# A hybrid mixer layer on eight cores: attention stages moved to the front, and x by tokens turned on TensorE instead of loaded

## The chip, the cores and the metric

One Trainium2 chip, all 8 cores, one launch. Each core computes 128 of the 1024 tokens, and no core waits for another. The metric is the time in device microseconds (us) of the slowest core; lower is better. The chip's TensorE has two clock levels, 1.2 and 2.4 GHz; "granted clock" in the profile is the share of the upper one.

## The reference, cut to what matters

One pre-norm layer over x (1024 tokens, 2048 channels, float32) with three parallel mixers, then a final norm:

```
h    = rmsnorm(x) * norm_g
proj = h @ w_in               # 2048 x 5120: ua, va, ga | q, k, v, gb | xc, gc
ya   = gelu(ua) * (w_s @ layernorm(gelu(va)) + b_s)      # blocks of 128 tokens
yb   = attention(q, k, v)     # 16 heads of 64, chunks of 64 tokens, window 128, sinks, relative bias
yc   = (trailing means of xc, windows 2/4/8/16, minus xc) @ w_pool * c_scale
mix  = [ya * silu(ga), yb * silu(gb), yc * silu(gc)]
x    = x + mix @ w_out        # 2048 x 2048
out  = rmsnorm(x) * final_g
```

## The kernel before, in words

**Steps.** A core holds its 128 tokens and 64 before them (192 columns, SPAN) and streams all of w_in and w_out through SBUF once. The stream is cut into 56 steps (STEPS, L46) of 512 weight rows by 512 columns, 1 MB each: four steps (c = 0 to 3) for each of ten projections in the order of PROJECTIONS (L43: kv, xc, va, ua, q0, q1, ga, gc, gb0, gb1; numbers 0 to 39), then sixteen for w_out: for each quarter c of the mixed channels the output columns o0, o1, o2 (40 to 51), and o3 for all four quarters at the end (52 to 55). Steps below 16 and the last five are loaded and split in halves, the first and the last step in quarters (`parts`, L63).

**One step.** SyncE (SP) issues its load into one of six buffers `w_raw` (L257 to L272); the load of step n waits until the low half of step n-6 is made. ScalarE (ACT) writes the rounded high half `w_hi` (L417), VectorE (DVE) the rest `w_lo` = raw - high (L611), and TensorE (PE) runs three products: high x high, low x high and high x low (L816, L817, L821; for kv and xc L798 and L805). `w_hi` and `w_lo` have four buffers, and ACT and DVE split three steps ahead of PE (AHEAD). Each engine is one queue in program order; what else a stage needs is put between two steps by number (L80 to L97). A bank of PSUM is taken by the first step of a projection after a wait in `bank_free` (L825).

**What lies between the steps.** For attention piece m (four pieces): scores on PE behind step SCORES_AT[m] (23, 26, 29, 32), softmax on DVE (`softmax_scores`, one step on), exponentials on ACT (three on), the turned probabilities on PE (five on), copied by ACT (six on), the values on PE (eight on), and behind every second piece `attended_out` on DVE. Mixer A: gelu by ACT from PSUM, layernorm with three instructions on GpSimd (POOL) (L370 to L372), `spatial_mix` on PE, `gate_sgu` on DVE. Mixer C: `pool_rows_of_x` on POOL (L319), `pool_map` on PE. Each gated quarter is turned on PE (`turn_mix`) and split by ACT and DVE (`mix_high`, `mix_low`) before the steps of w_out that use it.

**POOL's queue** (L338 to L400): constants, a broadcast of four rows (L345), the store of the small relative-bias table to DRAM (L350), the sums of squares (`sum_squares`, L311), two sinks, `pool_rows_of_x`, the mask of w_s, the bias (L365), layernorm, the scaling of w_pool (L376), two more sinks, the load of final_g, the products of attention with its gates (L390), a second broadcast (L394), and the last weighing (L399).

**SP's queue**: besides the weights, the maps behind load 20, the bias behind load 22 (after a wait for the stored table, L287), and behind load 36 `x_own` (L292 to L296): 768 KB, x by tokens for the output columns of o0 to o2, which DVE adds to PSUM in `add_own` (L708). For the columns of o3, PE itself turns x by channels (`x_raw`) into PSUM (`residual`, L849). `x_own_sb` lies over the first two thirds of `x_raw`.

Of the kernel before, what the change touches and what calls it, by code (L numbers as in the profile page):

```python
# [15 lines left out]
ALU = mybir.AluOpType  # L16
# [26 lines left out]
PROJECTIONS = ("kv", "xc", "va", "ua", "q0", "q1", "ga", "gc", "gb0", "gb1")  # L43
MIX_QUARTERS = ("a", "c", "b0", "b1")
MIX_A, MIX_C, MIX_B = 0, 1, (2, 3)
# [35 lines left out]
AT_KV = 5  # L81
# [29 lines left out]
def build(nc, x_t, x_own, w, consts, rel_maps, rows, maps, final_g, out):  # L111
    table = nc.dram_tensor("rel_table", [2, REL, HEADS // 2], F32).ap()
    with ExitStack() as ctx:
# [43 lines left out]
        mix = {name: place(f"mix_{name}", [P, G]) for name in ("a", "c", "b0", "b1")}  # L157
# [56 lines left out]
        SWAP_BANK = (side[1][:, 0:4], pair[0][:, 0:4])  # L214
# [29 lines left out]
        x_own_loaded, y_added = sem("x_own_loaded"), sem("y_added")  # L244
# [12 lines left out]
        def _(sp):  # L257
# [24 lines left out]
            for n in range(4, N):  # L282
# [20 lines left out]
        def _(pool):  # L303
# [43 lines left out]

            pool.wait_ge(table_copied, 1)
# [3 lines left out]
            sum_squares()  # L352
# [6 lines left out]
            pool_rows_of_x()  # L359
            pool.wait_ge(late_loaded, 16)  # L360
            pool.memset(w_s_sb[CHUNK:P, :, 0:CHUNK], 0.0).then_inc(consts_set, 1)
            pool.wait_ge(consts_set, 4)

# [3 lines left out]
            pool.wait_ge(bias_ready, 2)  # L367

# [6 lines left out]
            pool_rows = w_pool_sb.rearrange("p g d -> p (g d)")  # L375
            pool.tensor_tensor(pool_rows, pool_rows, c_scale_sb, ALU.mult).then_inc(map_scaled, 1)  # L376
            pool.wait_ge(map_scaled, 1)

            for m in range(2, PIECES):

                pool.wait_ge(exp_done, 4 * (m - 1))
                set_sinks(m)

            pool.wait_ge(scores_read, PIECES)
            final_row = final_g_sb[:].rearrange("p c d -> p (c d)")
            pool.dma_start(final_row[0:1, :], final_g).then_inc(final_g_loaded, 16)
# [16 lines left out]
        def _(sc):  # L403
# [67 lines left out]

            def evict(name, tile):

                sc.wait_ge(step_done, last_step(name) + 1)
                sc.wait_ge(ln_done, 1)
                sc.activation(tile[:], BANK[name], ACT.Copy, scale=rstd[:]).then_inc(early_copied, 1)
# [16 lines left out]
            def silu(i, name):  # L493
                if i not in MIX_B:
                    sc.wait_ge(early_copied, i + 1)
                    sc.activation(mix[i][:], mix[i][:], ACT.Silu).then_inc(gated[i], 1)
                else:
                    sc.wait_ge(step_done, last_step(name) + 1)
                    sc.activation(mix[i][:], BANK[name], ACT.Silu, scale=rstd[:]).then_inc(gated[i], 1)
# [36 lines left out]
            for J in range(N):  # L536
# [25 lines left out]
                if J == AT_GELU[0]:  # L562
                    gelu("va", va, va_done)
                if J == AT_GELU[1]:
                    gelu("ua", ua, ua_done)
# [4 lines left out]
                for i, name in enumerate(("ga", "gc", "gb0", "gb1")):  # L570
# [22 lines left out]
        def _(ve):  # L593
# [56 lines left out]
            def attended_out(i):  # L650
                ve.wait_ge(exp_done, 8 * (i + 1))
                ve.wait_ge(sums_swapped, i + 1)
                for c in range(2):
# [4 lines left out]
                                         SWAP_BANK[i][r, :].rearrange("p (m a) -> p m a", m=2))  # L658
# [63 lines left out]
            for J in range(N):  # L722
# [19 lines left out]
                if J == AT_GELU[0] + 1:  # L742
# [29 lines left out]
        def _(pe):  # L772
# [52 lines left out]
            def bank_free(name):  # L825
                if name == "xc":
                    pe.wait_ge(table_copied, 1)
                elif name == "va":
                    pe.wait_ge(kv_summed, 1)
                elif name == "q0":  # L830
                    pe.wait_ge(va_done, 1)
                elif name == "q1":
                    pe.wait_ge(ua_done, 1)
                elif name == "ga":
                    pe.wait_ge(q_scaled, 1)
                elif name == "gc":
# [3 lines left out]
                elif name == "gb1":  # L840
                    pe.wait_ge(early_copied, 2)
                elif name == "o0":
# [3 lines left out]
                elif name == "o3":  # L846
                    pe.wait_ge(attended_done, 2)
# [80 lines left out]
            def values(m):  # L928
                pe.wait_ge(probs_copied, m + 1)
                pe.wait_ge(v_copied, 1)  # L930
                if m == 0:
                    pe.wait_ge(sgu_gated, 1)
                elif m == 2:
# [10 lines left out]
            def swap_sums(i):  # L944
# [4 lines left out]
                else:  # L949
                    pe.wait_ge(gated[MIX_B[0]], 1)  # L950
# [138 lines left out]
```

## Time and profile before

| | |
|---|---|
| time before, median of 2 runs | 214.81 us (214.55 to 215.07) |
| the profiled execution's own time | 214.47 us |
| its span on the slowest core (core 6), first to last instruction | 212.7 us (cores: 208.8 to 212.7) |
| busy: PE, DVE, ACT, POOL | 193.3, 174.1, 151.1, 67.3 us |
| moved by DMA | 63.43 MB |
| chain that ended last, by engine | DMA 35%, DVE 28%, PE 20%, ACT 8% |

The profile is one execution on the slowest core. Its span leaves out 1.8 us of the time (214.47 - 212.7). A busy PE is not PE at its peak, since matmuls are pipelined and their ends are modelled; that an engine waits is told by the idle time before an instruction and by what ended it ("<-"). "issue" is time in which the engine waited for nothing that the profile shows. L12 is line 12 of the kernel before.

### The profile page before, as it was taken

How to read it: one execution, taken by the hardware profiler on the slowest of the kernel's cores; microseconds unless marked ns; L12 is line 12 of the kernel's file. 1: busy time of each engine (PE TensorE's matmuls, PEld its weight loads, DVE VectorE, ACT ScalarE, POOL GpSimd, SP SyncE). 2: the span in 40 equal slices, each digit the busy share in tenths (PEclk: the TensorE clock that was granted, in tenths of full speed). 3: DMA queues.
4: the chain of work that ended last, by engine and by line, in shares of the span. 5: the costliest groups of instructions: out<-in, count | busy, mean ns of one | idle time of the engine just before them, and what ended most of it. 6: DMA issues, size and time to landing. Idle time of an engine off the chain costs nothing.

```text
span 212.7 us, 2737 instructions; the slowest of 8 cores (208.8 to 212.7 us)
## 1 busy us (share of the span) xinstructions
PE 193.3 (91%) x1026; PEld 160.7 (76%) x1026; DVE 174.1 (82%) x147; ACT 151.1 (71%) x181; POOL 67.3 (32%) x45
## 2 busy tenths in 40 slices
PE   7559999997999999969999979999999999999950
PEld 7549999996887768747868757778777888888830
DVE  0488866999999999547598899985999959698962
ACT  3559975866677695466669997849968696757932
POOL 1040300893059993069920020010400500610440
PEclk9995999999999999988999999999999999999997
DMA  6999999999999999999999999999999999996005
GB/s 104 251 342 328 321 317 323 329 316 298 331 333 335 336 325 337 250 380 311 330 330 347 337 331 315 326 354 307 342 334 337 331 337 305 348 295 232 24 0 197
DMA packets 13711, 63.43 MB, mean 298 GB/s; under 512 B 1745, under 2 KB 2049, under 8 KB 9217
## 3 DMA queue, kind: packets, MB, share of 16 engines
q1 hardware_dynamic: 13408, 63.18, 91.5%
q8 instruction: 8, 0.13, 0.2%
q10 hardware_dynamic: 194, 0.05, 0.2%
q14 instruction: 5, 0.04, 0.1%
q0 software_dynamic: 96, 0.02, 0.0%
HBM read 62.19 MB, written 1.06 MB: 297 GB/s over the span
## 4 chain that ended last, share of the span: by engine, by line
DMA 35%; DVE 28%; PE 20%; ACT 8%; issue 4%; SPq 2%; ACTq 0%
DMA w_raw<-w_dram 35%; DVE w_lo L611 24%; ACT w_hi L417 5%; PE rest L821 4%; PE rest L816 4%; PE rest L817 4%; PE quad L816 1%; PE quad L817 1%; PE quad L821 1%; PE quad L939 1%; SPq L265 1%; SPq L259 1%; DVE y L712 1%; DVE kv_t L632 1%; PE quad L925 1%
## 5 line engine op out<-in xcount | busy, mean ns | idle before, releaser
L611 DVE TENSOR_TENSOR w_lo<-w_raw,w_hi 128x1024 fp32r<-128x1024 f32 (+2 forms) x81 | 142.8, 1795 | 27.4 <-ACT w_hi L417 27.1
L417 ACT ACTIVATE w_hi<-w_raw 128x1024 fp32r<-128x1024 f32 (+2 forms) x81 | 111.3, 1384 | 44.0 <-DMA w_raw<-w_dram 43.6
L816 PE MATMUL rest<-w_hi,x_split 128*128 128x512 f32 x128 | 52.2, 408 | 1.2 <-DVE kv_t L627 1.2
L817 PE MATMUL rest<-w_hi,x_split 128*128 128x512 f32 x128 | 50.7, 396 | 0.0
L821 PE MATMUL rest<-w_lo,x_split 128*128 128x512 f32 x128 | 36.9, 400 | 2.2 <-DVE w_lo L611 2.1
L821 PEld LDWEIGHTS rest<-w_lo,x_split 128*128 128x128 f32 x128 | 23.8, 191 | 9.8 <-DVE w_lo L611 5.2
L816 PEld LDWEIGHTS rest<-w_hi,x_split 128*128 128x128 f32 x128 | 24.3, 190 | 6.5 <-DVE kv_t L627 1.4
L817 PEld LDWEIGHTS rest<-w_hi,x_split 128*128 128x128 f32 x128 | 24.5, 191 | 4.7
L816 PE MATMUL quad<-w_hi,mix_hi 128*128 128x512 f32 x64 | 25.4, 397 | 0.0
L817 PE MATMUL quad<-w_hi,mix_lo 128*128 128x512 f32 x64 | 25.0, 390 | 0.0
L798 PE MATMUL rest<-x_split,w_hi 128*128 128x384 f32 x64 | 15.3, 382 | 5.0 <-ACT w_hi L417 4.9
L821 PE MATMUL quad<-w_lo,mix_hi 128*128 128x512 f32 x64 | 18.4, 392 | 0.4 <-DVE w_lo L611 0.4
L798 PEld LDWEIGHTS rest<-x_split,w_hi 128*128 128x128 f32 x64 | 12.6, 219 | 5.7 <-issue 3.2
L821 PEld LDWEIGHTS quad<-w_lo,mix_hi 128*128 128x128 f32 x64 | 12.0, 188 | 3.3 <-DVE w_lo L611 0.8
L816 PEld LDWEIGHTS quad<-w_hi,mix_hi 128*128 128x128 f32 x64 | 12.0, 188 | 2.5
L817 PEld LDWEIGHTS quad<-w_hi,mix_lo 128*128 128x128 f32 x64 | 12.0, 188 | 2.4
L390 POOL TENSOR_TENSOR mix_b<-mix_b,attended 128x512 f32<-128x512 f32 x2 | 5.5, 2748 | 24.5 <-DVE attended L661 14.9
L603 DVE SCALAR_TENSOR_TENSOR x_split<-x_raw,consts_sb,x_split 128x192 fp32r<-128x192 f32 x16 | 7.9, 535 | 5.0 <-ACT x_split L407 4.9
L315 POOL TENSOR_TENSOR x_square<-x_square 128x768 f32<-128x768 f32 x3 | 7.4, 2461 | 13.9 <-issue 13.8
L798 PE MATMUL quad<-x_split,w_hi 128*128 128x288 f32 x64 | 10.3, 303 | 0.0
L399 POOL TENSOR_TENSOR y<-y,final_g_sb 128x512 f32<-128x512 f32 x3 | 4.9, 1631 | 15.5 <-ACT rest L516 15.5
L805 PEld LDWEIGHTS rest<-x_split,w_lo 128*128 128x128 f32 x64 | 9.3, 208 | 0.1
(128 smaller groups left out, 197.3 us busy)
## 6 DMA issues: line engine op xcount, KB each, us to landing
w_raw<-w_dram SPq DMA_DIRECT2D x35, 1024.0 KB, 14.6
w_raw<-w_dram SPq DMA_DIRECT2D x38, 512.0 KB, 14.9
w_raw<-w_dram SPq DMA_DIRECT2D x8, 256.0 KB, 10.5
x_raw<-x_t_dram SPq DMA_DIRECT2D x3, 384.0 KB, 10.4
out_dram<-y SPq DMA_DIRECT2D x4, 256.0 KB, 2.6
x_own_sb<-x_own_dram SPq DMA_DIRECT2D x1, 768.0 KB, 12.2
maps_sb<-maps_dram SPq DMA_DIRECT2D x1, 512.0 KB, 12.3
bias<-rel_table SPq DMA_DIRECT2D x2, 256.0 KB, 14.0
```

Source lines behind the costliest of these rows:

```text
L259: sp.dma_start(x_raw[:, 4 * c:4 * c + 4, :], x_t[c]).then_inc(x_loaded[c - 1], 16)
L315: settle(pool.tensor_tensor(x_square[:, 0:4, :], x_square[:, 0:4, :], x_square[:, 4 * c:4 * c + 4, :], ALU.add))
L390: pool.tensor_tensor(mix[i][:], mix[i][:], attended[:, half, :], ALU.mult).then_inc(mixed[i], 1)
L399: pool.tensor_tensor(y[:, c, :], y[:, c, :], final_g_sb[:, c, :], ALU.mult).then_inc(y_weighed, 1)
L417: sc.activation(w_hi[n % SPLIT_SLOTS][:, at], w_raw[n % RAW_SLOTS][:, at], ACT.Copy).then_inc(hi_done, 1)
L603: ve.scalar_tensor_tensor(out=x_split[:, k, 1, :], in0=x_raw[:, k, :], scalar=norm_g_sb[:, k:k + 1], in1=x_split[:, k, 0, :].bitcast(F32), ...
L611: ve.tensor_tensor(w_lo[n % SPLIT_SLOTS][:, at], w_raw[n % RAW_SLOTS][:, at], w_hi[n % SPLIT_SLOTS][:, at].bitcast(F32), ALU.subtract).the ...
L798: pe.matmul(banks[:, t, 0:2 * span], w_hi[n % SPLIT_SLOTS][:, at], x_split[:, kt, :, first_token:SPAN], start=kt == 0, stop=False)
L805: mm = pe.matmul(banks[:, t, 0:span], w_lo[n % SPLIT_SLOTS][:, at], x_split[:, kt, 0, first_token:SPAN], start=False, stop=kt == KT - 1)
L816: pe.matmul(bank, high(kt), hi, start=kt == 0 and not begun, stop=False)
L817: pe.matmul(bank, low(kt), hi, start=False, stop=False)
L821: mm = pe.matmul(bank, high(kt), w_lo[n % SPLIT_SLOTS][:, G * k:G * k + G], start=False, stop=kt == KT - 1)
```

## The change

The ten projections come in the order kv, xc, q0, q1, va, ua, gb0, gb1, ga, gc, and the mixed quarters in the order b0, b1, a, c. Scores go behind steps 15, 18, 21 and 24; gelu works in SBUF on copies that ACT made earlier, and follows attention's exponentials. POOL sums the squares before it stores the bias table, makes the bias before `pool_rows_of_x`, and does layernorm behind sinks, maps and the load of final_g. SP waits for the stored table behind load 11 (before: 22) and loads the maps behind load 22 (before: 20). `x_own` is loaded no more: behind steps 10, 11 and 12 PE turns four tiles of `x_raw` into a bank of `quad`, and ACT copies the bank over `x_raw`'s place; the scores of piece 0 wait for the three copies.

```diff
-PROJECTIONS = ("kv", "xc", "va", "ua", "q0", "q1", "ga", "gc", "gb0", "gb1")
-MIX_QUARTERS = ("a", "c", "b0", "b1")
+PROJECTIONS = ("kv", "xc", "q0", "q1", "va", "ua", "gb0", "gb1", "ga", "gc")
+MIX_QUARTERS = ("b0", "b1", "a", "c")
...
-AT_KV = 5
+AT_KV = 4
-AT_GELU = (last_step("va") + 1, last_step("ua") + 1)
-AT_LN = AT_GELU[1] + 1
-AT_SGU = AT_LN + 9
-SCORES_AT = (23, 26, 29, 32)
+SCORES_AT = (15, 18, 21, 24)
-AT_SWAP = (30, 38)
-AT_SILU = (35, 36, last_step("gb0") + 1, last_step("gb1") + 1)
-AT_MIX = (36, 37)
-AT_POOL_MAP = 36
-AT_MIX_TURN = (38, 39, 42, 45)
-AT_MAPS, AT_BIAS, AT_OWN = 20, 22, 36
+AT_GELU = SCORES_AT[3] + TO_EXP + 1
+AT_LN = AT_GELU + 2
+AT_SWAP = (25, 30)
+AT_SGU = 36
+AT_SILU = (AT_LN + 1, AT_LN + 2, last_step("ga") + 1, last_step("gc") + 1)
+AT_MIX = (AT_SILU[2] + 2, AT_SILU[3] + 1)
+AT_POOL_MAP = 39
+AT_MIX_TURN = (36, 37, 39, 42)
+AT_BIAS, AT_MAPS, AT_OWN = 11, 22, 10
...
-                if n == AT_OWN:
-                    sp.wait_ge(x_lo_done, KT)
-                    sp.wait_ge(x_squared, 4)
-                    sp.dma_start(x_own_sb[:], x_own).then_inc(x_own_loaded, 16)
...
+            sum_squares()
             pool.wait_ge(table_copied, 1)
             for t in range(2):
                 pool.dma_start(table[t].rearrange("(i x) m -> x i m", i=2),
                                table_sb[:, :, HEADS // 2 * t:HEADS // 2 * t + HEADS // 2]).then_inc(table_stored, 16)
-            sum_squares()
...
+            pool_rows_of_x()
+            for m in range(2, PIECES):
+                pool.wait_ge(exp_done, 4 * (m - 1))
+                set_sinks(m)
...
+            def copy_own(c):
+                if c == 0:
+                    sc.wait_ge(x_lo_done, KT)
+                    sc.wait_ge(x_squared, 4)
+                sc.wait_ge(own_turned, c + 1)
+                sc.activation(x_own_sb[:, c, :], quad[:, c, :], ACT.Copy).then_inc(own_copied, 1)
...
-            def gelu(name, tile, done):
-                sc.wait_ge(rstd_done, 1)
-                sc.wait_ge(step_done, last_step(name) + 1)
-                sc.activation(tile[:], BANK[name], ACT.Gelu, scale=rstd[:]).then_inc(done, 1)
+            def gelu(i, tile, done):
+                sc.wait_ge(early_copied, i + 1)
+                sc.activation(tile[:], tile[:], ACT.Gelu).then_inc(done, 1)
...
+                for c in range(3):
+                    if J == AT_OWN + 1 + c:
+                        copy_own(c)
-                for name, tile in (("ga", mix[MIX_A]), ("gc", mix[MIX_C])):
+                for name, tile in (("va", va), ("ua", ua), ("gb0", mix[MIX_B[0]])):
                     if J == last_step(name) + 1:
                         evict(name, tile)
...
             def add_own(c):
                 ve.wait_ge(step_done, last_step(f"o{c}") + 1)
-                ve.wait_ge(x_own_loaded, 16)
+                ve.wait_ge(own_copied, c + 1)
...
+            def turn_own(c):
+                if c == 0:
+                    pe.wait_ge(xc_summed, 1)
+                for t in range(4):
+                    mm = pe.transpose(quad[:, c, P * t:P * t + P], x_raw[:, 4 * c + t, HALO:SPAN], ident[:])
+                mm.then_inc(own_turned, 1)
...
                 if m == 0:
-                    pe.wait_ge(xc_summed, 1)
+                    pe.wait_ge(own_copied, 3)
...
             def spatial_mix():
                 pe.wait_ge(ln_done, 1)
-                pe.wait_ge(xc_summed, 1)
+                pe.wait_ge(attended_done, 2)
```

The waits of `bank_free` follow the new order (q0 waits for `kv_summed`, va and ua for the scaled queries, gb0, gb1 and ga for ACT's copies of va, ua and gb0, gc for the gate of b1, o3 for `sgu_gated`).

## Rows read from the trace of the kernel before

**Rows 1.** Windows: length, busy PE, PEld, DVE, ACT, POOL, then granted clock, DMA share, GB/s

```profile
140.00:160.00 20.00, 19.97 (x127) 16.04 (x127) 17.12 (x16) 16.53 (x22) 2.70 (x2) 1.00 1.00 331
160.00:180.00 20.00, 20.00 (x106) 16.28 (x105) 17.47 (x16) 15.49 (x12) 3.21 (x1) 1.00 0.98 326
...
180.00:185.00 5.00, 5.00 (x24) 4.14 (x23) 4.08 (x2) 3.15 (x2) 2.26 (x1) 1.00 1.01 352
```

**Rows 2.** Waits that fall in 125 to 206 us: in total, times, longest

```profile
ACT w_hi L417 <- DMA w_raw<-w_dram: 13.2, 14, 3.5
...
PE rest L821 <- DVE w_lo L611: 1.3, 1, 1.3
...
PE quad L821 <- DVE w_lo L611: 0.4, 1, 0.4
```

**Rows 3.** PE's waits that fall in 40 to 125 us

```profile
PE rest L901 <- ACT q L449: 2.2, 2, 2.0
PE rest L816 <- DVE kv_t L627: 1.2, 1, 1.2
```

**Rows 4.** The chain of waits: start us, us, what

```profile
125.46 1.20 PE rest L821 x4
...
129.82 0.62 PE quad L939 x16
130.44 0.59 PE quad L925 x4
...
133.79 0.65 PE quad L915 x8
...
139.19 0.91 PE rest L821 x4
...
146.82 1.13 PE rest L970 x8
...
158.24 0.44 PE rest L980 x4
```

**Rows 5.** DMA issues: engine, count, KB each, median us to landing

```profile
x_own_sb<-x_own_dram SPq DMA_DIRECT2D x1, 768.0 KB, 12.2
```

**Rows 6.** Groups by line and form: busy, mean ns, idle before

```profile
L611 DVE TENSOR_TENSOR w_lo<-w_raw,w_hi 128x2048 fp32r<-128x2048 f32 x35 | 82.6, 2385 | 17.8 <-ACT w_hi L417 17.7
L417 ACT ACTIVATE w_hi<-w_raw 128x2048 fp32r<-128x2048 f32 x35 | 66.5, 1912 | 25.5 <-DMA w_raw<-w_dram 25.5
...
L469 ACT ACTIVATE probs_t<-quad 128x512 f32<-128x512 f32 x4 | 2.3, 578 | 0.0
...
L852 PE MATMUL quad<-ident,x_raw 128*128 128x128 f32 x4 | 0.6, 272 | 0.0
```

**Rows 7.** POOL's instructions in order of time

```profile
13.24 2.50 POOL L345 PARTITION_BROADCAST rows_sb<-rows_sb  x1 [11.34 <-issue]
22.79 1.63 POOL L350 DMA_DIRECT2D rel_table<-table_sb  x2 [7.04 <-ACT table_sb L435]
38.18 7.54 POOL L315 TENSOR_TENSOR x_square<-x_square 128x768 f32<-128x768 f32 x3 [13.76 <-issue]
...
47.76 1.46 POOL L317 TENSOR_TENSOR x_square<-x_square 128x192 f32<-128x192 f32 x1
...
106.19 1.28 POOL L376 TENSOR_TENSOR maps_sb<-maps_sb,rows_sb 128x512 f32<-128x512 f32 x1
```

**Rows 8.** The table's DMAs: duration of the bias issues in ns, landing of all four

```profile
L289 SPq DMA_DIRECT2D bias<-rel_table x2: 587/622/656, 75.8 to 76.4; - x2
...
DMA to landing us min/median/max: 5.9/9.1/15.9
```

**Rows 9.** The window from the start to 49 us, columns as in Rows 1

```profile
0.00:49.00 49.00, 42.47 (x278) 41.50 (x278) 35.51 (x37) 34.38 (x48) 15.49 (x16) 0.93 0.96 293
```

**Rows 10.** DVE in order of time: the weight split beside POOL's L376

```profile
106.31 3.31 DVE L611 TENSOR_TENSOR w_lo<-w_raw,w_hi 128x2048 fp32r<-128x2048 f32 x1 [1.35 <-ACT w_hi L417]
```

More of the change, by code:

```diff
@@ L108, with build @@
 HEAD_ORDER = [tile_heads(2 * m + t)[a] for t in range(2) for m in range(PIECES) for a in range(2)]
-def build(nc, x_t, x_own, w, consts, rel_maps, rows, maps, final_g, out):
+def build(nc, x_t, w, consts, rel_maps, rows, maps, final_g, out):
     table = nc.dram_tensor("rel_table", [2, REL, HEADS // 2], F32).ap()
@@ L156, in build @@
         at_mix = top[0]
-        mix = {name: place(f"mix_{name}", [P, G]) for name in ("a", "c", "b0", "b1")}
+        mix = {name: place(f"mix_{name}", [P, G]) for name in ("a", "c", "b1", "b0")}
         mix = [mix[name] for name in MIX_QUARTERS]
@@ L367, in _ @@
             pool.wait_ge(bias_ready, 2)
+            pool_rows_of_x()
+            for m in range(2, PIECES):
+                pool.wait_ge(exp_done, 4 * (m - 1))
+                set_sinks(m)
+            pool.wait_ge(sink_set, PIECES)
+            pool.wait_ge(late_loaded, 16)
+            pool.memset(w_s_sb[CHUNK:P, :, 0:CHUNK], 0.0).then_inc(consts_set, 1)
+            pool.wait_ge(consts_set, 4)
+            pool_rows = w_pool_sb.rearrange("p g d -> p (g d)")
+            pool.tensor_tensor(pool_rows, pool_rows, c_scale_sb, ALU.mult).then_inc(map_scaled, 1)
+            pool.wait_ge(map_scaled, 1)
+            pool.wait_ge(scores_read, PIECES)
+            final_row = final_g_sb[:].rearrange("p c d -> p (c d)")
+            pool.dma_start(final_row[0:1, :], final_g).then_inc(final_g_loaded, 16)
             pool.wait_ge(ln_inv, 1)
@@ L373, in _ @@
             pool.wait_ge(ln_done, 1)
[L375 to L386, printed above, removed]
             for half, i in enumerate(MIX_B):
@@ L493, in silu @@
             def silu(i, name):
-                if i not in MIX_B:
-                    sc.wait_ge(early_copied, i + 1)
+                if name == "gb0":
+                    sc.wait_ge(early_copied, 3)
                     sc.activation(mix[i][:], mix[i][:], ACT.Silu).then_inc(gated[i], 1)
                 else:
+                    sc.wait_ge(map_scaled, 1)
                     sc.wait_ge(step_done, last_step(name) + 1)
@@ L558, in _ @@
                         exponentials(m)
-                for name, tile in (("ga", mix[MIX_A]), ("gc", mix[MIX_C])):
+                for c in range(3):
+                    if J == AT_OWN + 1 + c:
+                        copy_own(c)
+                for name, tile in (("va", va), ("ua", ua), ("gb0", mix[MIX_B[0]])):
                     if J == last_step(name) + 1:
                         evict(name, tile)
[L562 to L565, printed above, removed]
+                if J == AT_GELU:
+                    gelu(0, va, va_done)
+                if J == AT_GELU + 1:
+                    gelu(1, ua, ua_done)
                 if J == AT_LN:
@@ L569, in _ @@
                     xc_low()
-                for i, name in enumerate(("ga", "gc", "gb0", "gb1")):
+                for i, name in enumerate(("gb0", "gb1", "ga", "gc")):
                     if J == AT_MIX_TURN[i]:
@@ L827, in bank_free @@
                     pe.wait_ge(table_copied, 1)
+                elif name == "q0":
+                    pe.wait_ge(kv_summed, 1)
                 elif name == "va":
[L829 to L834, printed above, removed]
                     pe.wait_ge(q_scaled, 1)
-                elif name == "gc":
+                elif name == "ua":
                     pe.wait_ge(q_scaled, 2)
@@ L841, in bank_free @@
                     pe.wait_ge(early_copied, 2)
+                elif name == "ga":
+                    pe.wait_ge(early_copied, 3)
+                elif name == "gc":
+                    pe.wait_ge(gated[MIX_B[1]], 1)
                 elif name == "o0":
@@ L976, in turn_mix @@
                     pe.wait_ge(v_copied, 1)
+                elif i == 1:
+                    pe.wait_ge(attended_done, 2)
                 elif i >= 2:
@@ L995, in _ @@
                     turn_values()
+                for c in range(3):
+                    if n == AT_OWN + c:
+                        turn_own(c)
                 for i in range(2):
@@ L1034, in weight_steps @@
                "xc": span(4096, G), "gb0": four(3072, 0), "gb1": four(3072, 4), "ga": span(1024, G), "gc": span(4608, G)}
-    mixed_rows = (span(0, G), span(1536, G), four(512, 0), four(512, 4))
+    mixed_rows = (four(512, 0), four(512, 4), span(0, G), span(1536, G))
     steps = []
@@ L1072 @@
             "x_t": tokens.T.reshape(4, 4, P, SPAN).transpose(0, 2, 1, 3),
-            "x_own": tokens[HALO:, 0:3 * G].reshape(TOKENS, 3, G),
             "consts": np.concatenate([norm_g[0].reshape(KT, P).T, sinks, a_b_s[0].T,
@@ L1079 @@
     nc = bacc.Bacc("TRN2", target_bir_lowering=False, num_devices=1, dynamic_dma_scratch_size=2048)
-    names = ("x_t", "x_own", "w", "consts", "rel_maps", "rows", "maps", "final_g")
+    names = ("x_t", "w", "consts", "rel_maps", "rows", "maps", "final_g")
     args = []
```

29 lines of the change are left out of this document (11 added, 18 removed).

## The prediction, made before the changed kernel had run

> **What bounds the kernel now.** I read the windows first. From 140 to 180 us the 16 DMA engines are taken whole (share 0.98 to 1.00) at 326 to 331 GB/s, and PE is busy for 19.97 and 20.00 of 20 us [rows 1]; from the start to 49 us the DMA share is 0.96 [rows 9]. Both look like the bound, so the waits come next. From 125 us to the end PE waits only twice, 1.3 and 0.4 us, both for a low half of a weight [rows 2]; ScalarE (ACT) waits 14 times and 13.2 us for weights to land. So the end is set by PE, and DMA is just behind. PE's earlier waits are few: 2.2 us for scaled queries, 1.2 us for kv [rows 3].
>
> How far apart are the two bounds? A weight needs at least one split on ACT, one on VectorE (DVE) and one step on PE behind its landing: 1.91 + 2.39 us [rows 6] and a PE step, twelve products of which four take 0.91 us, so 2.73 [rows 4], 7.0 us in all. 1 MB takes 1.049 MB / 331 GB/s = 3.17 us to load [rows 1]. PE gains 3.17 - 2.73 = 0.44 us a step on DMA while it has nothing else to do, and loses ground where attention lies between steps: a piece costs it 0.65 (scores), 0.59 (turned probabilities) and 0.62 us (values), the pooling map 1.13, a turn of a quarter 0.44 [rows 4]. Before, nearly all of that falls behind 125 us, and PE needs the rest of the run to get back to the loads.
>
> **DMA: the term that goes.** The load of 768 KB [rows 5] is 0.786 MB, at 331 GB/s 2.38 us (2.23 at the 352 of the best stretch) [rows 1]. The engines have no gap in which it hides, so every weight behind step 36 lands 2.4 us sooner. Bias and maps only change places ahead of step 24; their bytes stay. Alone this would be worth little: PE waits 0.4 us for weights at the end [rows 2].
>
> **PE: work that moves forward.** I compare what PE does behind step 30, whose last product ends at 125.46 + 1.20 = 126.66 us [rows 4]. Before: values of four pieces (2.48), turned probabilities of three (1.77), scores of one (0.65), pooling map 1.13, four turns 1.76: 7.8 us beside the steps. After: values of one piece 0.62, the pooling map 1.13, four turns 1.76, and the spatial product, which comes behind step 36 now and has the eight instructions of the pooling map, 1.13: 4.6 us. The two small swaps of sums are left out. PE's work behind step 30 shrinks by 3.2 us. What it takes on earlier is absorbed there, as PE is then paced by loads (the 2.2 us of rows 3 are such a wait: ACT, which scales the queries, stood at a weight that had not landed). The wait of 1.2 us for kv should go too, since the sums of squares no longer run beside DVE there. I take PE to end step 30 when it did before.
>
> **The turns and copies of x.** Three times four transposes, the form of today's `residual`, 0.6 us busy for four [rows 6] and 0.44 for four in a row [rows 4]: 1.3 to 1.8 us on PE in steps 10 to 12. Three copies from PSUM by ACT at 0.58 us [rows 6]: 1.7 us. Both lie at 57 to 67 us. PE pays them back at 0.44 us a step over four steps before it meets the loads near step 20; ACT has 3.17 - 1.91 = 1.26 us to spare a step. Cost on the path: none; with no such cover 1.8 us on PE. The first copy waits for PE behind step 10; behind it stands the split of step 14, which needs step 10 done anyway for its buffer. The gelu that reads SBUF and not PSUM, the extra ACT copies (about 0.6 us each) and the same count of table loads fit into ACT's spare time.
>
> **The wait that is added on SP.** Behind load 11 SP waits for the stored table, and loads 12, 13 and 14 stand behind that wait. POOL now stores after the sums of squares. Its broadcast ends at 13.24 + 2.50 = 15.74 us; between it and arithmetic lies a stall of "issue", 11.34 us ahead of the broadcast and 13.76 us ahead of the additions [rows 7]. The additions then begin at 27.1 to 29.5 us, last 47.76 + 1.46 - 38.18 = 11.04 us [rows 7], and end at 38.1 to 40.5. The store's two issues take 1.63 us [rows 7] and land at least 5.9 us later [rows 8]: SP goes on at 45.6 to 48.0 us. How long do the queued loads last? Twelve steps and x are 12.58 + 1.57 = 14.16 MB; at a mean of 293 GB/s [rows 9] that is 48.3 us. An issue of the bias takes 0.62 us [rows 8], and I allow 1.1 us until its bytes flow (an estimate from that duration), so DMA is dry for 0 to 0.9 us. I take 0.3.
>
> **Sum.** DMA: -2.4 + 0.3 = -2.1 us. PE alone: -3.2 and the 0.4 it waited, about -3.6. The smaller gain decides: DMA bounds the end, 2.1 us sooner. From landing of the last weight to the end nothing changes. 214.47 - 2.1 = 212.4 us for an execution like the profiled one, which lies 0.34 under the median of the runs; against the median 212.7. I predict 212.6 us, 1.0% less.
>
> **A rule against it.** Layernorm's three POOL instructions move to about 133 to 143 us, where DVE splits at 2.3 us a step and forms attention's outputs. In the trace POOL's L376, of 128x512 like two of them, takes 1.28 us, and the split that DVE began 0.12 us behind it took 3.31 us [rows 7, 10] where the mean is 2.39 [rows 6]. The Trainium skill says the same ("SBUF — State Buffer", "Who interferes with whom"): a DVE instruction with two inputs in SBUF contends with a POOL instruction that reads SBUF, and whichever began first holds the shared port for its whole length. The trace agrees, and so which of the two begins first counts. If POOL begins first all three times, DVE loses 3 x 0.9 = 2.8 us just ahead of the spatial product; if DVE does, nothing.
>
> **Rivals.**
> 1. *PE stays the bound* (0.20). Layernorm's instructions hold DVE (2.8 us), POOL's two gate products, 2 to 3 us each, come right behind them and PE waits for the first turn; that uses up the 3.2 us. Only the 0.4 us that PE waited for weights comes back: 214.1 us. For it: PE, not DMA, is wait-free before. Against: the loads are 2.4 us sooner only in that same stretch, so PE may slip by 1.5 us (3.6 - 2.1) with no effect.
> 2. *SP's wait starves DMA* (0.10). Should the additions end as late as before, 49.2 us, the table lands at 49.2 + 1.6 + 5.9 = 56.7 and bytes flow again at 57.8: DMA is dry for 9.5 us from 48.3, and the end is 9.5 - 2.4 = 7.1 us later: 214.5 + 7.1 = 221.6 us. It decides from a landing of the table at 48.3 - 1.1 + 2.4 = 49.6 us on; there the change gains nothing. For it: the stall ahead of the additions is 11 to 14 us long and unexplained by the rows. Against: it would have to begin 9 us behind the broadcast.
> 3. *Both bounds give more* (0.12). With PE ahead, buffers come free sooner; if loads then move at 340 instead of 331 GB/s over the last 30 steps (31.5 MB), 2.5 us more go: 209.9 us. For it: the stretch from 180 to 185 us has 352 GB/s [rows 1]. Against: the DMA share is full already, so the queue is not what limits.
> My forecast has 0.58.
>
> **How the numbers follow.** Forecast 212.6 with 211.5 to 213.7; rival 1 at 214.1 lies above, rival 3 at 209.9 below. With the terms' bounds (dry time up to 0.9 us more or less, PE slip up to 3 us) the range is 210.2 to 215.4; most of rival 2 and half of rival 3 stay outside. About 2% is what a measurement of this kernel can tell from no change: under 210.5 is faster (rival 3 and a little of the forecast, 0.13), over 219.1 slower (most of rival 2, 0.08), within 0.79.
>
> **What would show it.** Right: no `x_own` among the DMA issues; ACT's waits for weights in the last 60 us about as long as now and PE waiting a little for low halves there; the bias issued by SP at 46 to 48 us; last weights landing about 2 us sooner. Wrong: PE wait-free to the end (rival 1); a slice near 50 us with little DMA (rival 2); over 335 GB/s behind 120 us (rival 3); a PE that ends step 30 later than 127 us.

## The result, and the profile after

The changed kernel takes 213.3 us (median of all executions) beside 215.2 us for the kernel before in the same comparison; the ratio is 0.9934 [0.9915, 0.9954], 0.66% or 1.4 us less, where 1.0% was forecast. The time lies inside the forecast's range and the gain is clear of no change, but it is a third smaller than forecast, and 1.0% lies outside the interval. The profiled execution has 213.79 us and a span of 212.0 us (core 2), against 214.47 and 212.7. Some executions ran with the cores of a die at a lower granted clock: the ratios and the table of spans leave them out, and the third group, where the kernel before ran so every time and e10's profile did on cores 4 and 5, is compared within itself, its landings by cores 0 to 3.

Page of the profile after: the shares of the chain that ended last, and what DMA moved.

```profile
DMA 46%; DVE 28%; ACT 14%; issue 6%; SPq 3%; PE 1%; ACTq 0%; DVEq 0%
...
HBM read 61.40 MB, written 1.06 MB: 295 GB/s over the span
```

Before, PE had 20% of that chain and DMA 35%; now PE has 1%. This is the chain of the slowest core alone: behind 125 us it holds 14 to 29 us of loads on cores 1, 2, 3, 6 and 7 of this execution, and none on cores 0, 4 and 5. No `x_own` is left among the DMA issues [rows 5].

The windows of after, core 2, the stretches of [rows 1] (columns as there):

```profile
140.00:160.00 20.00, 18.66 (x94) 15.05 (x93) 19.94 (x19) 12.62 (x10) 10.81 (x4) 1.00 0.99 317
160.00:180.00 20.00, 19.65 (x89) 16.00 (x89) 17.10 (x10) 15.37 (x12) 3.18 (x1) 1.00 0.99 323
180.00:185.00 5.00, 5.00 (x24) 4.14 (x23) 4.18 (x2) 2.99 (x3) 0.00 (x0) 1.00 1.02 351
```

PE, which filled 19.97 and 20.00 of 20 us, has gaps now. DMA is as full as before, but on this core it moves 317 and 323 GB/s in place of 331 and 326. DVE is busy 19.94 of 20 us between 140 and 160 us.

The waits of after in 125 to 206 us, core 2 [rows 2]:

```profile
ACT w_hi L413 <- DMA w_raw<-w_dram: 9.4, 14, 1.6
...
PE rest L828 <- DVE w_lo L618: 1.5, 3, 0.7
...
PE rest L994 <- DVE mix_a L707: 0.6, 1, 0.6
```

and PE's in 40 to 125 us [rows 3]:

```profile
PE rest L907 <- DVE kv_t L639: 0.5, 1, 0.5
...
PE rest L915 <- ACT q L445: 0.4, 1, 0.4
```

The waits for kv (1.2 us) and for the queries (2.0 us) have become half a microsecond each. In the tail ACT still waits 14 times for weights, though shorter (9.4 us for 13.2), and PE waits a little for low halves and for gates.

The steps, from the two profiled executions, as the mean over the eight cores, in us from the start: when a step's weights had landed, and when PE ended it.

```
behind step         11     16     24     30     36     44     55
landed, before    50.9   67.5   96.5  116.2  135.1  163.0  197.8
landed, after     51.7   70.1   97.1  116.1  135.6  161.0  195.7
PE end, before    60.7   75.4  103.1  125.6  145.7  173.6  204.5
PE end, after     58.9   77.0  104.5  124.7  144.1  171.0  201.5
```

At step 36 both have loaded the same bytes (`x_own` came behind it), and after is 0.5 us late; at step 55 it is 2.1 us early. PE ends step 36 1.5 us sooner all the same, half of the 3.0 us that it gains by its end. From the end of step 40 to its last product PE needs 42.3 us on seven of the eight cores (before: 43.1 on seven), whatever the loads do: there it runs at its own pace in both kernels. The mean of the eight spans falls from 211.5 to 209.3 us, by 2.2. The time falls by less, because it is that of one core:

```profile
core 0: 210.4 us, clock 0.978
core 1: 207.7 us, clock 0.979
core 2: 212.0 us, clock 0.992
core 3: 207.8 us, clock 0.994
...
core 6: 210.4 us, clock 0.978
core 7: 208.4 us, clock 0.984
```

Before, six of the eight cores lay between 211.7 and 212.7 us. After, they lie apart, and the even ones are late. The window from 48 to 190 us of cores 2 and 3 of after:

```profile
48.00:190.00 142.00, 137.01 (x697) 107.36 (x696) 120.94 (x90) 107.49 (x119) 41.10 (x24) 1.00 1.00 325
...
48.00:190.00 142.00, 139.05 (x711) 109.93 (x710) 122.39 (x92) 109.51 (x121) 42.94 (x24) 1.00 1.00 330
```

The even cores have 325 to 327 GB/s in this execution, the odd ones 330 to 331. It does not belong to the kernel: in two more profiles of the same kernel (`r_changed` and `r_changed_b` below) all eight cores have 330 to 332. What does return is that weights land later on even cores, the last ones by 2.4 us here, 1.6 in `r_changed`, and by 2.7 in the kernel before. Of the 23 executions of the comparison the slowest core was an even one in 21; of the kernel before's 41 in the first two groups below, in 33.

### The profile page after: what moved, and what is told of

It reads as the page before. It is cut to its first block, busy times and chain, and to the rows that moved or that the text cites. A ratio compares the mean times of both kernels' runs of the same rounds, so it can differ in the third digit from the quotient of the medians.

```text
span 212.0 us, 2767 instructions; the slowest of 8 cores (207.7 to 212.0 us)
## 1 busy us (share of the span) xinstructions
PE 194.0 (92%) x1038; PEld 159.7 (75%) x1038; DVE 173.4 (82%) x147; ACT 152.7 (72%) x185; POOL 62.7 (30%) x45
## 4 chain that ended last, share of the span: by engine, by line
DMA 46%; DVE 28%; ACT 14%; issue 6%; SPq 3%; PE 1%; ACTq 0%; DVEq 0%
DMA w_raw<-w_dram 46%; DVE w_lo L618 25%; ACT w_hi L413 9%; SPq L265 2%; DVE y L719 1%; SPq L259 1%; ACT rest L520 1%; ACT logits L457 1%; PE rest L994 1%; ACT L583 1%; ACT probs_t L465 0%; DVE ua L689 0%; SPq L276 0%; ACT y L597 0%; DVE attended L668 0%
## 5 line engine op out<-in xcount | busy, mean ns | idle before, releaser
L828 PEld LDWEIGHTS rest<-w_lo,x_split 128*128 128x128 f32 x128 | 23.2, 188 | 10.2 <-DVE w_lo L618 5.7
L823 PEld LDWEIGHTS rest<-w_hi,x_split 128*128 128x128 f32 x128 | 24.1, 188 | 5.9 <-ACT w_hi L413 0.8
L824 PEld LDWEIGHTS rest<-w_hi,x_split 128*128 128x128 f32 x128 | 24.1, 188 | 4.5
L805 PE MATMUL rest<-x_split,w_hi 128*128 128x384 f32 x64 | 14.6, 368 | 3.1 <-ACT w_hi L413 3.1
L805 PEld LDWEIGHTS rest<-x_split,w_hi 128*128 128x128 f32 x64 | 11.8, 206 | 3.6 <-issue 2.7
L812 PE MATMUL rest<-x_split,w_lo 128*128 128x192 f32 x64 | 9.6, 291 | 0.9 <-DVE w_lo L618 0.9
L310 POOL TENSOR_TENSOR x_square<-x_square 128x768 f32<-128x768 f32 x3 | 6.5, 2159 | 11.6 <-issue 10.6
## 6 DMA issues: line engine op xcount, KB each, us to landing
x_raw<-x_t_dram SPq DMA_DIRECT2D x3, 384.0 KB, 10.8
```

The lines of the kernel that those rows point to most:

```text
L310: settle(pool.tensor_tensor(x_square[:, 0:4, :], x_square[:, 0:4, :], x_square[:, 4 * c:4 * c + 4, :], ALU.add))
L805: pe.matmul(banks[:, t, 0:2 * span], w_hi[n % SPLIT_SLOTS][:, at], x_split[:, kt, :, first_token:SPAN], start=kt == 0, stop=False)
L812: mm = pe.matmul(banks[:, t, 0:span], w_lo[n % SPLIT_SLOTS][:, at], x_split[:, kt, 0, first_token:SPAN], start=False, stop=kt == KT - 1)
L823: pe.matmul(bank, high(kt), hi, start=kt == 0 and not begun, stop=False)
L824: pe.matmul(bank, low(kt), hi, start=False, stop=False)
L828: mm = pe.matmul(bank, high(kt), w_lo[n % SPLIT_SLOTS][:, G * k:G * k + G], start=False, stop=kt == KT - 1)
```

## The experiments

All ratios are to the kernel before on the same chip, but for the third group. The table has, for each group, the spans of all cores in all compared executions: their mean, the mean of the slowest core, and the means of even and odd cores (us).

```
                       runs   mean  slowest   even    odd
kernel before            23  208.9    209.8  209.3  208.6
e1_order_with_load        9  207.2    209.7  208.8  205.6
e2_old_order_turned      11  208.6    209.5  208.8  208.4
e3_turned_and_loaded      5  207.6    210.3  208.6  206.7
e4_store_first            6  207.0    208.3  207.6  206.5

kernel before            18  208.7    209.7  209.1  208.3
r_changed                 7  206.4    208.0  207.1  205.7
e7_less_load             12  206.7    208.8  207.4  206.0
e8_less_pe                6  206.1    207.5  206.8  205.4
e6_no_bias_load           6  203.9    204.8  204.1  203.6

r_changed_b               5  207.6    209.3  208.1  207.0
e9_bias_from_weights      3  206.6    207.8  207.1  206.0
e5_bias_14                5  207.8    208.4  208.0  207.6
e10_bias_on_pool          3  207.5    208.7  208.1  206.9
```

**Which half of the change does it?** The theory: before, PE bounds the end, and loads do in the new order; so neither half alone is worth much, and both together are. The rival: one half carries the gain and the other is idle.

`e1_order_with_load` is the changed kernel with the load of `x_own` put back behind load 36, and no turns:

```diff
-AT_BIAS, AT_MAPS, AT_OWN = 11, 22, 10
+AT_BIAS, AT_MAPS, AT_OWN = 11, 22, 36
...
+                if n == AT_OWN:
+                    sp.wait_ge(x_lo_done, KT)
+                    sp.wait_ge(x_squared, 4)
+                    sp.dma_start(x_own_sb[:], x_own).then_inc(x_own_loaded, 16)
```

> The changed kernel with one part undone: x_own is loaded behind load 36 as before, and nothing is turned or copied behind steps 10 to 12. Theory (with the new order PE is ahead, and the bytes of the load decide): 2.1 us slower than the changed kernel, ratio to the kernel before 1.000 to 1.006. Rival (PE is the bound in the new order too, the load is hidden): within 0.5 us of the changed kernel, ratio 0.992 to 0.996.

Measured: 0.999 [0.9975, 1.0005]. The new order alone gives the time nothing that counts. The table tells more: the mean over the cores falls by 1.7 us, the odd cores gain 2.9 us (208.6 to 205.6), the even ones 0.5, and the time goes by the slowest. In its profile the last weights land 3.4 us later on even cores (195.8 and 192.4), and behind 125 us the chain that ended last holds 15 to 43 us of loads on six of the eight cores. In `e4_store_first` below, on the same chip and with no `x_own` to load, it holds none on any core. So by the chains the load of `x_own` is what kept the slowest cores back here. From 48 to 190 us its even cores load 332 to 333 GB/s, its odd ones 335 to 336.

`e2_old_order_turned` is the kernel before with the other half: `x_own` not loaded, but turned behind steps 10 to 12 and copied.

```diff
-AT_MAPS, AT_BIAS, AT_OWN = 20, 22, 36
+AT_MAPS, AT_BIAS, AT_OWN = 20, 22, 10
...
-                    sp.dma_start(x_own_sb[:], x_own).then_inc(x_own_loaded, 16)
...
+                    mm = pe.transpose(quad[:, c, P * t:P * t + P], x_raw[:, 4 * c + t, HALO:SPAN], ident[:])
```

> The kernel before with one part of the change alone: old order of stages, x_own not loaded, turned on PE behind steps 10 to 12 and copied by ACT. Theory (in the old order PE runs without a wait from 126 us to the end, so the bytes are not on the path): gain of 0 to 0.6 us, ratio to before 0.997 to 1.001, with last weights landing about 2 us sooner and PE ending as before. Rival (the bytes alone make the gain): 2.4 us, ratio 0.989.

Measured: 0.998 [0.9964, 0.9996], 0.4 us, the forecast's figure for this half alone. Even and odd cores stay alike (208.8 and 208.4). Behind 125 us the chain that ended last is PE's for 65 us on every core and holds no load: with PE as the bound, whose work is the same on every core, it does not matter that some have their weights sooner. Behind the landing of the last weight PE needs 8.7 us here, 6.7 in the kernel before (mean over the cores of the profiled executions): the weights are early and wait for PE.

`e3_turned_and_loaded` is the changed kernel, turns and copies included, which loads `x_own` behind load 36 all the same.

> The changed kernel with turns and copies kept and x_own loaded all the same behind load 36 (over the copies, with the same numbers). Theory: as the run with the load and no turns, within 0.4 us, since turns and copies lie beside other work; so 2 us slower than the changed kernel, ratio to before 1.000 to 1.006. Rival (the turns cost PE 1.3 to 1.8 us on the path): 1.3 us or more slower than the run without turns.

Measured: 1.002 [1.0002, 1.0039]. Beside e1 this is 0.3% or 0.6 us more, where at most 0.4 was expected; the two intervals just touch, and the mean over the cores differs by 0.4 us. So the rival's 1.3 us or more did not come, but a small cost of the turns and copies is not excluded.

**Does SP's wait for the table cost?** `e4_store_first` lets POOL store the table before the sums of squares.

```diff
-            sum_squares()
             pool.wait_ge(table_copied, 1)
             for t in range(2):
                 pool.dma_start(...)
+            sum_squares()
```

> The changed kernel with POOL storing the bias table before the sums of squares, as before. Theory (part of the missing gain is DMA that waits for SP behind load 11): the bias is issued at about 38 us and not at 42 to 46, mean landing of load 24 about 0.5 us sooner, time 0.3 to 1.0 us less than the changed kernel, ratio to before 0.989 to 0.993. Rival (the engines are busy all the while, and the bias transfer itself is slow wherever it stands): same as the changed kernel within 0.3 us, ratio 0.992 to 0.995.

Measured: 0.9925 [0.9899, 0.9951], what the changed kernel has in the other two comparisons (0.9934 and 0.9924). This ratio fits the theory as well as the rival; the landings decide. SP issues the bias at 33.3 us in place of 43.7 (mean over the cores), yet the weights of step 24 land at 94.9 us, and in e1 and e3, which have the wait, on the same chip at 94.6 and 94.8: nothing is gained. The window from 42 to 54 us tells why. First after, then e4, both core 2 (busy PE, PEld, DVE, ACT, POOL, then clock, DMA share, GB/s):

```profile
42.00:54.00 12.00, 12.00 (x78) 11.04 (x78) 9.41 (x9) 6.64 (x8) 0.00 (x0) 1.00 1.01 250
54.00:66.00 12.00, 11.85 (x58) 9.53 (x58) 9.55 (x10) 8.18 (x11) 5.75 (x4) 1.00 1.01 336
```

```profile
42.00:54.00 12.00, 11.63 (x62) 9.40 (x61) 12.00 (x10) 7.37 (x9) 8.12 (x5) 1.00 0.99 278
```

The DMA engines are not dry here (share 1.01; over the cores of after 0.94 to 1.01): they are slow, 250 GB/s (250 to 280 over the cores), and go back to 336 right behind it.

**What bounds the tail now?** `r_changed` is the changed kernel again, as the base of its group; `e8_less_pe` leaves out the low-by-high product in steps 41 to 44 (PE has 3.6 us less to do); `e7_less_load` loads only half of the weights of steps 41 and 42 (1 MB less).

```diff
+                        if n not in (41, 42, 43, 44):
                             pe.matmul(bank, low(kt), hi, start=False, stop=False)
```

```diff
+                if n in (41, 42):
+                    sp.dma_start(w_raw[n % RAW_SLOTS][:, 0:W // 2], piece[:, 0:W // 2]).then_inc(w_loaded[n % RAW_SLOTS][part], 16)
+                    return
```

> The changed kernel itself, on the chip of the next three, so that each is compared with it there. Both theories: ratio to the kernel before 0.991 to 0.996.

> The changed kernel with 3.6 us less work on PE: the product of the low half of the mixed channels with the high half of the weights is left out in steps 41 to 44 (16 products), all loads stay. Theory: the loads hold, 0 to 0.8 us less than the changed kernel, with PE waiting for weights at the end. Rival A (PE alone bounds it): 2 to 3.6 us less.

> The changed kernel with 1 MB fewer bytes: of the weights of steps 41 and 42 only the first half is loaded (the other half is what the buffer held), all instructions stay. Theory (the loads bound the slowest cores now, and PE is 0.5 to 1.5 us behind that bound): last weights land 3 us sooner, time 0.5 to 1.5 us less than the changed kernel, then PE holds. Rival A (PE alone bounds the new order): 0 to 0.3 us less. Rival B (loads alone bound it): 3 us less.

Measured: r_changed 0.9924 [0.9897, 0.9952]; e8 0.9903 [0.9876, 0.9929]; e7 0.9951 [0.9922, 0.998]. Taking 3.6 us from PE gives 0.4 us, as the theory had it, though PE then waits for a gate and not for weights, as will be seen. Taking 1 MB from the loads, 3.2 us, gives nothing, and that misses the theory's 0.5 to 1.5 us: the loads are not the bound here. The chain that ended last says the same. In r_changed it holds no load behind 125 us on any of the eight cores. Core 2 (start, us, what):

```profile
133.87 3.38 DVE w_lo L618
...
138.52 7.70 DVE w_lo L618 x3
...
152.85 0.61 DVE mix_a L707
...
162.03 0.61 DVE mix_c L701
162.64 0.04 issue
162.69 0.66 PE rest L994 x4
...
199.00 0.24 PE quad L828
```

DVE is on it from 130.7 us to the gate of mixer A (`mix_a`), and again up to the gate of mixer C (`mix_c`). PE waits 0.6 us to turn the first and 0.3 us to turn the second, and behind the second it does not wait again. That is why e8 gains so little: in it PE waits 1.4 to 1.6 us for the gate of mixer C, which DVE makes no sooner. So in this profile DVE holds PE a little up to 163 us (PE's waits behind 125 us are 1.1 to 1.6 us in all on each core), and PE itself sets the rest. No run takes work from DVE, so how much that would give is not shown.

In e7 the weights of steps 43 to 50 land 3 us sooner than in r_changed, the last ones 1.3: SP issues the loads no sooner (that of step 50 at 164.6 us for 163.9), since each waits for a buffer. And four of its eight cores lose time in another place. Core 2 of e7:

```profile
150.80 2.30 POOL L393 PARTITION_BROADCAST final_g_sb<-final_g_sb  x1 [8.25 <-issue]
...
151.26 3.85 DVE L621 TENSOR_TENSOR w_lo<-w_raw,w_hi 128x2048 fp32r<-128x2048 f32 x1
```

```profile
PE rest L997 <- DVE mix_a L710: 2.2, 1, 2.2
```

```profile
155.00:160.00 5.00, 4.24 (x15) 3.46 (x16) 4.63 (x5) 3.55 (x4) 0.00 (x0) 0.71 0.95 303
```

POOL's second broadcast began 0.46 us ahead of the split that DVE makes before the gate of mixer A; the split took 3.85 us in place of 2.28, PE waited 2.2 us for the gate (`mix_a`) in place of 0.6, and in the next stretch the granted clock is 0.71, a part of it at the lower level. Over all 96 cores in the profiles of the new order, the split took 3.6 to 4.2 us on the 9 where the broadcast began 0.08 us or more ahead of it, and 2.3 on all others; there PE waited 1.9 to 2.8 us. In r_changed no core is among them, in e7 cores 0, 2, 3 and 4 are. On e7's other four cores the span is 0.4 us shorter than on the same cores of r_changed, by one execution each: so little are 3.2 us of loading worth in the tail.

**What does the bias at the front cost?** `e6_no_bias_load` leaves out the transfer, and with it the relative bias: POOL sets zeros, and SP does not wait.

> The changed kernel without the transfer of the bias: POOL writes zeros in its place, SP neither waits for the table nor loads it (the relative bias is left out). Its 0.52 MB are worth 1.6 us at 331 GB/s. Theory (the transfer holds the engines longer than its bytes, as 250 GB/s over 12 us in the changed kernel's trace suggest): weights behind step 13 land 2.5 to 4.5 us sooner, time 0.8 to 2 us less than the changed kernel, where PE holds again. Rival (only its bytes and no dry time): weights land 1.6 us sooner, time 0.5 to 1.0 us less.

Measured: 0.9774 [0.9737, 0.9812], 3.2 us under r_changed, twice the 1.6 us that its 0.52 MB are worth at 331 GB/s, and more than the theory's 0.8 to 2. By the mean of the cores, step 13 lands 2.4 us sooner than in r_changed, step 24 2.5 and the last 2.8, and PE ends 2.4 sooner (195.8 for 198.2). So the time saved on DMA at the front comes through to the end, where a megabyte in the tail counted nothing. The steps tell the difference: in r_changed PE ends step 20 7.0 us behind the landing of its weights, what the prediction's sum gives as the least, and step 40 11.0 us behind it. At the front loads hold PE, and all that follows moves with them.

Why twice its bytes? Three kernels, beside `r_changed_b` as their base: the same bytes from a row of the weights in place of the small table, whose rows overlap (`e9_bias_from_weights`, the relative bias is left out so); the transfer behind load 14 (`e5_bias_14`); and on POOL's queue with no wait on SP (`e10_bias_on_pool`).

```diff
-                                     bass.AP(table.tensor, REL * (HEADS // 2) * t, [[HEADS // 2, CHUNK], [1, P * HEADS // 2]])
+                                     w[50, CHUNK * t * 1024:CHUNK * (t + 1) * 1024].rearrange("(p d) -> p d", p=CHUNK)
```

```diff
-AT_BIAS, AT_MAPS, AT_OWN = 11, 22, 10
+AT_BIAS, AT_MAPS, AT_OWN = 14, 22, 10
```

```diff
+            pool.wait_ge(table_stored, 16 * 2)
+            for t in range(2):
+                pool.dma_start(bias[CHUNK * t:CHUNK * t + CHUNK, 1, :, :].rearrange("p s m -> p (s m)"), ...)
```

> The changed kernel as it is, on the chip of this group, as the base for the three runs beside it. Every theory: 0.992 to 0.994 of the kernel before. The last weights should land some 2 us sooner than before by the mean of the cores, and the window from 42 to 54 us should show 250 to 280 GB/s at a DMA share near 1.

> The bias is read from 0.52 MB of the weights that lie one behind the other, not from the small table whose rows overlap; the wait of SP, the two issues, the bytes and the places in SBUF stay. The relative bias is left out of the result so. Theory A, the overlapping rows of a small table are what makes this transfer slow: it costs its bytes (1.6 us at 331 GB/s) and not 2.8; the window from 42 to 54 us comes near 300 GB/s, and the time falls by 0.8 to 1.3 us against the changed kernel (-0.5%). Theory B, it is the form of the transfer (64 partitions with 4 KB each) or the wait of SP: the time stays within 0.2% of the changed kernel, and the window stays at 250 to 280 GB/s.

> SP waits for the table and loads the bias three loads later (behind load 14). Theory A, the bias costs what its transfer costs wherever it stands: within 0.2% of the changed kernel. Theory B, its place matters because SP's wait or the busy time of the front makes it slow: 0.3 to 0.6% faster than the changed kernel. Should the mask of the bias on GpSimd become late for the scores of the first pieces, TensorE would wait there, and the time would rise by up to 1%.

> GpSimd issues the bias on its own queue as soon as the table is stored, beside the weights of SP's queue; SP waits for no table any more. Theory A, the transfer occupies the engines for the same time in any queue: the time stays within 0.2% of the changed kernel. Theory B, part of the 2.8 us is time in which SP's queue stands behind the slow transfer, and packets of two queues fill each other's gaps: the last weights land 0.5 to 1.5 us sooner and the time is 0.3 to 0.7% under the changed kernel; it would then beat both kernels.

Measured, by the median of the compared executions: r_changed_b 210.8 us (5 of them), e9 209.5 (3), e5 210.1 (5), e10 210.6 (3). The landing of the last weight, as the mean over cores 0 to 3 of one profiled execution each, is 193.7, 192.2, 193.0 and 192.6 us. With so few executions these differences have no interval worth the name. r_changed_b has the window that was expected (269 GB/s at a share of 1.00); its forecast ratio can't be read here. e9's 1.3 us less in time is what theory A gives the overlapping rows, but its window has 277 GB/s and not 300:

```profile
42.00:54.00 12.00, 12.00 (x75) 10.80 (x74) 9.78 (x9) 7.36 (x9) 0.00 (x0) 1.00 1.01 277
```

and that of e6, with no bias at all, 300 (by the mean over the cores 270 in r_changed_b, 282 in e9, 302 in e6). So the overlapping rows may be a part of it, place and queue perhaps 1 us or nothing; why the transfer costs more than its bytes stays open, as does the part of the slowness near 50 us that no run here took away. Behind load 14 the cores lie closest together (208.0 and 207.6 on even and odd ones, slowest 208.4 for 209.3), which would be 1 us off the time; five executions don't prove it. No version that computes the same beats the changed kernel for certain.

## Why the prediction came out as it did

**The loads came 2.1 us sooner, as forecast.** The mean landing of the last weight moved from 197.8 to 195.7, and the two terms can be read apart. Up to step 36 the loads lost 0.5 us, from there to the end they gained 2.6: forecast 0.3 and 2.4. The name of the first term was wrong. It was called time in which DMA is dry, behind SP's wait; e4 removes that wait with no gain, and the windows show engines at 250 GB/s with hardly a gap. The loads queued ahead of it also lasted longer than the sum's 48.3 us: step 11 landed at 51.7 us.

**"DMA bounds the end" did not hold in general.** It fits the slowest core of the first profile and four others. It does not fit cores 0, 4 and 5 there, nor five cores of r_changed_b and any of r_changed, the same kernel, where the chain goes from ACT and DVE by the gates to PE with no load behind 125 us; and e7 loads 1 MB less for nothing. Half of PE's gain stands at step 36, where the weights land later than before. The change works in two parts. The new order takes work from PE on every core, and gives 1.7 of the 1.9 us by which the mean over the cores falls (e1 and e4, one chip). Without the load of `x_own` the weights keep the late cores back no more, or less, which is worth 0.2 us in the mean and 1.4 in the mean of the slowest core. "Alone this would be worth little" held for both halves: neither gives the time more than 0.4 us, both together 1.6 (e4).

**What the sum left out: PE's waits for DVE.** "PE alone: about -3.6 us" put PE 1.5 us ahead of the loads. Two runs on one chip, both without the load, measure it. In e2, the old order, PE has no wait behind 125 us and needs 77.6 us from the end of step 30 to its last product, on every core. In e4, the new order, it needs 76.1 us by the mean, of which 1.6 are waits for low halves and gates. So its work shrinks by 3.2 us, as the sum had it, but half of that goes into waits for DVE, which the sum put at nothing. With the 0.6 us by which step 30 ends sooner, PE ends 2.1 us sooner in e4 than in e2, and not 3.6. That this is as much as the loads gain is why the forecast came near; no step of the sum has it, so that much of the hit is luck.

**From the mean core to the time.** "The smaller gain decides" treats eight cores as one. By the second group the mean core gains 2.3 us and the slowest 1.8; in the first comparison the mean span of the profiles falls by 2.2 us and the time by 1.4. Before, even and odd cores differ by 0.8 us (209.1 and 208.3), after by 1.4 (207.1 and 205.7), so 0.5 to 0.8 us is given back between the mean and the slowest core. Why even cores get their weights later is not shown.

The Trainium skill says ("HBM Reference", "Specifications (TRN2)") that two cores share one memory's bandwidth, and that with both streaming each gets about its equal share. The rows agree in r_changed, with 331 to 332 GB/s on all cores from 48 to 190 us; in the first profile of after they lie up to 6 GB/s apart, 325 to 331.

**PE's work around step 30.** In the first pair of profiles PE ends its last product 3.0 us sooner, and 0.9 of these stand at step 30 (125.6 to 124.7), which it was taken to end when it did before. One reason was missed in the rows of before. The wait of 2.0 us for the queries, read as absorbed, had a second price:

```profile
90.00:95.00 5.00, 3.03 (x13) 2.17 (x12) 2.29 (x1) 2.90 (x3) 2.51 (x1) 0.86 1.02 374
95.00:100.00 5.00, 5.00 (x20) 3.96 (x18) 3.08 (x2) 3.96 (x4) 4.81 (x4) 0.80 1.00 318
```

That is core 6 of the kernel before. Behind the wait the granted clock is 0.86 and 0.80 over 10 us, 1.7 us of PE at full clock; cores 0, 1 and 2 show the same near 93 us, and none of the eight cores of after shows it behind 75 us. That the fall of the clock follows from the wait is read from the rows, no run was made for it alone, and not every such wait has one: of 13 waits of 1.9 to 2.9 us for the gate of mixer A in the profiles here, six were followed by it.

**SP's wait.** The bias was to be issued at 45.6 to 48.0 us; it came at 43.7 by the mean of the cores and at 42.5 on core 2, as the broadcast ended 1.7 us sooner, the stall ahead of the additions was 10.6 us and they took 10.8. POOL of after, core 2 (start, us, what, idle before):

```profile
11.40 2.64 POOL L340 PARTITION_BROADCAST rows_sb<-rows_sb  x1 [9.50 <-issue]
24.68 1.82 POOL L310 TENSOR_TENSOR x_square<-x_square 128x768 f32<-128x768 f32 x1 [10.64 <-issue]
...
35.51 1.63 POOL L346 DMA_DIRECT2D rel_table<-table_sb  x2
...
135.86 1.30 POOL L379 TENSOR_TENSOR va<-va,rows_sb 128x512 f32<-128x512 f32 x1
137.24 3.22 POOL L380 TENSOR_TENSOR va<-va,rows_sb 128x512 f32<-128x512 f32 x1
140.54 3.23 POOL L386 TENSOR_TENSOR mix_b<-mix_b,attended 128x512 f32<-128x512 f32 x1
```

The stall begins behind the broadcast, as the rows of before had it [rows 7]. Rival 2 needed it to end 9 us later.

**The shared port.** L379 and L380 have the same shape and take 1.30 and 3.22 us. DVE's splits beside them, core 2 of after:

```profile
132.31 2.29 DVE L618 TENSOR_TENSOR w_lo<-w_raw,w_hi 128x2048 fp32r<-128x2048 f32 x1 [0.93 <-ACT w_hi L413]
...
136.07 6.54 DVE L618 TENSOR_TENSOR w_lo<-w_raw,w_hi 128x2048 fp32r<-128x2048 f32 x2 [1.19 <-ACT w_hi L413]
...
143.79 5.58 DVE L618 TENSOR_TENSOR w_lo<-w_raw,w_hi 128x2048 fp32r<-128x2048 f32 x2
```

A split alone takes 2.3 us. The two from 136.07 us on took 3.24 and 3.38: the first began 0.21 us behind L379, the second behind L380. One of the two from 143.79 us on took 3.38, behind the second L386. So DVE loses 1.0 + 1.1 + 1.1 = 3.2 us, and as much on each of the other cores, two beside layernorm and one beside a gate product, where the prediction had 2.8 at most for layernorm. L380 and the first L386 began behind a split and took 3.2 us themselves. This agrees with [rows 10] and with the rule of the Trainium skill quoted there ("SBUF — State Buffer", "Who interferes with whom").

**Rival 1** came in part. Its mechanism is there in full, in DVE's fullest stretch (19.94 of 20 us), and in r_changed PE stays the bound and runs without a wait from 163 us to its end, which was to be the sign of this rival. But PE waits only 0.6 and 0.3 us for the turns, and the time fell by twice the 0.7 us that this rival left. How much of PE's waits comes from the 3.2 us that DVE loses was not tried.

**Rival 3** did not come: the windows behind 140 us have 317 and 323 GB/s on core 2, and from 100 to 190 us the eight cores of after have 329 to 334, not 340.

**Turns and copies of x**: PE ends step 16 1.6 us later than before while the loads there are 2.6 us later, and is ahead from step 30 on; e3 against e1 gives 0.6 us.

## What to carry to other kernels

Where two bounds lie within a few microseconds, a change that moves one of them is worth little, and it takes both at once, or a saving at the very front, where all that follows waits for the same bytes. Before an end is put down to loads, read the chain that ended last on every core and in a second execution: the page told of one core in one execution here. Count the waits for the engine that feeds the two bounds, too: those for DVE were in neither sum. Forecast the slowest core and not the mean. Read a wait of 2 us on TensorE together with the granted clock of the next 5 us: its price can be nearly twice the row.

## What the runs showed of the hardware that was not expected

- A full DMA share is no rate. In the 12 us in which the bias is loaded core 2 has a share of 1.01 and a rate of 250 GB/s (336 in the 12 us behind); the transfer costs 2.8 us of loading for 1.6 us worth of bytes (e6), and SP's wait has no part in that (e4).
- Which of two instructions of POOL and DVE begins first decides which of them pays, and a few tenths of a microsecond turn it: a broadcast of POOL that began 0.08 to 0.74 us ahead of a split of DVE made it 1.3 to 1.9 us longer, on 9 of 96 cores, and the broadcast, 2.3 us long on these, took 2.7 to 7.3 us on the others.
- Even and odd cores loaded at different rates in some profiles, 325 to 327 and 330 to 331 GB/s in after and 332 to 333 and 335 to 336 in e1, and alike in others, 330 to 332 in r_changed and r_changed_b and 329 to 332 in e2; the last weights land later on even cores in all of these.
- After a wait of PE of 1.4 to 2.9 us the granted clock fell to 0.66 to 0.86 in a following stretch of 5 us in some cases (kernel before, e1, e7) and not in others (cores 0 and 3 of e7, after 1.9 and 2.2 us); behind the waits of 0.4 to 0.5 us in core 2 of after (40 to 125 us) it did not.
